# Two layers of a four-branch trunk: attention by pairs of heads, with ten gate products and four kinds of smaller jobs placed between its pieces

**Profile.** The page is one execution under the profiler, slowest core; times in us unless marked ns, Lnnn a source line. Parts: engine busy times, 40 slices in busy tenths (PEclk is TensorE's granted clock), DMA queues, the critical chain, the costliest instruction groups (busy, mean ns, idle before and its releaser), DMA issues.

```text
span 2836.3 us, 31983 instructions
## 1 busy us (share of the span) xinstructions
PE 2557.8 (90%) x13412; PEld 1813.2 (64%) x13412; DVE 966.0 (34%) x2140; ACT 470.4 (17%) x819; POOL 256.8 (9%) x204
## 2 busy tenths in 40 slices
PE   7899988999999886999589989889999989599993
PEld 6676665655555465888477757656555555488882
DVE  0364334634444221111214643354444441211113
ACT  1221113410000031111022211143000000311112
POOL 0021112500000001000100111143000000100001
PEclk9899998999999977999769999999999999699997
DMA  6271000022322106999741000100233221289993
GB/s 246 87 217 44 30 30 23 1 89 89 119 110 84 74 30 256 366 365 369 275 158 45 31 31 30 41 13 31 75 119 119 92 102 48 90 310 367 363 356 135
DMA packets 88734, 386.95 MB, mean 136 GB/s; under 512 B 7184, under 2 KB 35216, under 8 KB 53392
## 3 DMA queue, kind: packets, MB, share of 16 engines
q1 hardware_dynamic: 64640, 298.86, 29.6%
q10 hardware_dynamic: 18192, 65.07, 5.7%
q0 software_dynamic: 5760, 20.97, 2.0%
HBM read 331.40 MB, written 53.48 MB: 136 GB/s over the span
## 4 chain that ended last, share of the span: by engine, by line
PE 86%; DVE 4%; POOL 3%; ACT 3%; DMA 2%; issue 1%; ACTq 0%; POOLq 0%; DVEq 0%
PE ps L603 31%; PE ps L709 13%; PE ps L636 7%; PE ps L649 6%; PE ps L717 6%; PE ps L630 3%; PE ps L771 2%; PE ps L743 2%; PE ps L856 2%; PE ps L595 2%; PE ps L701 2%; PE ps L840 2%; PE ps L829 2%; ACT h_sb L937 1%; POOL scr_sb L1607 1%
## 5 line engine op out<-in xcount | busy, mean ns | idle before, releaser
L603 PE MATMUL ps<-h_sb,ring_sb 128*128 128x128 f32 (+1 forms) x2176 | 599.4, 434 | 0.0
L603 PEld LDWEIGHTS ps<-h_sb,ring_sb 128*128 128x128 f32 x2176 | 333.8, 191 | 260.5 <-issue 260.4
L709 PEld LDWEIGHTS ps<-scr_sb,ring_sb 128*128 128x128 f32 x3200 | 373.9, 194 | 25.2 <-issue 25.2
L709 PE MATMUL ps<-scr_sb,ring_sb 128*128 128x128 f32 x3200 | 378.5, 277 | 2.4 <-ACT scr_sb L976 2.4
L649 PE MATMUL ps<-ring_sb,h_sb 128*128 128x256 f32 (+1 forms) x960 | 207.8, 376 | 34.8 <-ACT h_sb L937 20.2
L649 PEld LDWEIGHTS ps<-ring_sb,h_sb 128*128 128x128 f32 x960 | 176.4, 200 | 68.8 <-ACT h_sb L937 20.4
L636 PE MATMUL ps<-h_sb,ring_sb 128*128 128x320 f32 x704 | 203.1, 443 | 12.8 <-DVE fm_sb L1189 12.8
L636 PEld LDWEIGHTS ps<-h_sb,ring_sb 128*128 128x128 f32 x704 | 134.2, 193 | 77.0 <-DVE fm_sb L1189 14.5
L717 PE MATMUL ps<-ring_sb,scr_sb 128*128 128x512 f32 x400 | 179.6, 592 | 0.0
L1362 DVE COPY_PREDICATED scr_sb<-msk_sb,ps 128x128 f32<-128x128 uint8 x280 | 94.9, 339 | 187.1 <-PE ps L773 178.4
L969 ACT ACTIVATE scr_sb<-ps 128x640 f32<-128x640 f32 x64 | 45.0, 703 | 668.2 <-PE ps L603 668.2
(11 more groups left out here) (204 smaller groups left out, 2656.9 us busy)
## 6 DMA issues: line engine op xcount, KB each, us to landing
ring_sb<-ws SPq DMA_DIRECT2D x238, 1024.0 KB, 7.6
scr_sb<-sorted_rows ACTq DMA_DIRECT2D x50, 512.0 KB, 9.3
y_sorted<-fm_sb ACTq DMA_DIRECT2D x50, 512.0 KB, 9.4
mixb_sb<-ws SPq DMA_DIRECT2D x16, 1024.0 KB, 4.8
scr_sb<-ws SPq DMA_DIRECT2D x16, 1024.0 KB, 4.9
sorted_rows<-cst_sb SPq DMA_DIRECT2D x1, 12800.0 KB, 49.0
lpa_sb<-lpa ACTq DMA_DIRECT2D x2, 2562.0 KB, 9.8
x_sb<-xT ACTq DMA_DIRECT2D x1, 2560.0 KB, 19.5
```

Of the source, the lines that this page charges most:

```text
L603: mm = pe.matmul(dst[:, lo:hi_], w(k), src(k, lo, hi_), start=(k == 0), stop=(k == n_k - 1))
L709: mm = pe.matmul(dst[:, ft * P:(ft + 1) * P], w[:, k, :], hb[:, b % 2, k, :], start=(k == 0), stop=(k == KT - 1))
```

**Old kernel.**

| | us |
|---|---|
| median of 3 runs (lowest, highest) | 2838.75 (2838.72, 2840.56) |
| the profiled execution, its own time | 2838.08 |
| its span, first to last instruction | 2836.3 |
| DVE, ACT, POOL busy | 966.0, 470.4, 256.8 |
| mean granted clock of TensorE | 0.929 |

**Computes.**

```
h = rmsnorm(x) * (1 + sc1) + sh1        # adaLN: m = silu(c) @ w_ada, six chunks
parts = h @ w_in                        # hq hi hff hfb hog | naq nak nav | mu mv | sq sk sv | gates
A = gated linear recurrence, both directions, then a norm of each head, times silu(hog)
B = neighbourhood attention ("na"): 4 heads, latent queries on 512 latent + 128 context keys, bias
C = mu * (ws @ rmsnorm(mv) + b)         # chunked MLP mixing over the tokens of a chunk
D = windowed attention ("swa"): 4 query heads, 2 key heads, rotary, 256 or 384 latent + 128 context keys, sink
x = x + g1 * (sum_n sigmoid(gates_n) * (branch_n @ w_branch_n)) @ w_out
x = x + g2 * moe(rmsnorm(x) ...)        # 16 experts, top-2
```

**Change tried.**

- Attention works on pairs of heads: 20 units (branch, pair, tile). The two heads' score products lie on rows 0 to 63 and 64 to 127 of PE and go to banks 0-1 and 2-3; the value products lie on columns 0 to 63 and 64 to 127 and go to one bank. Transposes of both go to banks 4 to 6. DVE, ACT's copy and POOL handle both heads in one instruction (POOL's changes from a multiplication by a per-partition scalar to one by a broadcast operand); the exponential stays one for each head. One buffer of scores where there were two, two of probabilities where there were three, one of transposes where there were two. PE's order is s(step+1), pv(step-1), job, t(step), job.
- 34 jobs stand at those two places, all through slot 3 (bank 7): four sq halves, four mixing and four norm jobs in turn, two rotations, and the first ten gates (d, n) = (0,0) to (2,1) in 320-token halves ("pregate"), kept raw in the space of the recurrence's inputs; ACT makes their sigmoids after attention.
- The recurrence has 35 groups; its last five steps have one filled slot each. In `queries` DVE waits for POOL after the spread of the queries, not before.
- The head norm is inside attention: squares after step -1, silu of hog after step 0, logarithm and exponential at step 4, DVE's part after step 5.
- In merge the first ten pairs are `proj` alone; the sixteen modulation sums follow pairs 10 to 29.

```diff
-ATT_UNITS = [(b, h, i) for b in ("na", "swa") for h in range(HEADS) for i in range(TILES)]
+ATT_UNITS = [(b, p, i) for b in ("na", "swa") for p in range(2) for i in range(TILES)]
+NAT = len(ATT_UNITS)
+ATT_STEPS = range(-1, NAT + 1)
+ROW_OF = {(0, 0): 0, (1, 0): 1, (2, 0): 2, (0, 1): 3, (0, 2): 4, (0, 3): 5, (1, 1): 6, (1, 2): 7, (1, 3): 8, (2, 1): 9}
...
+MERGE = [(d, n) for d in range(KT) for n in range(NB)]
+SUM_AFTER = [len(ROW_OF) + k * (len(MERGE) - len(ROW_OF) - 1) // N_DVE_ADA for k in range(N_DVE_ADA)]
...
-        fill += [[Job("mlp", (a, i0, i1), (), True) for i0, i1 in ((0, 3), (3, TILES))] for a in range(2)]
...
-        fill += [[j] for j in fm_halves("sq", SQ)] + [[Job("rope", SQ + a, (), True) for a in range(2)]]
...
+        places = list(range(10)) + [2 * k + w for k in range(5, NK) for w in (0, 1) if w == 0 or k < 15]
...
-        add("hgrn_out", [Job("onorm", a) for a in range(2)])
+        sq = fm_halves("sq", SQ, LAST)
+        mlp = [Job("mlp", (a, i0, i1), (), LAST) for a in range(2) for i0, i1 in ((0, 3), (3, TILES))]
+        onorm = [Job("onorm", cols, (), LAST) for cols in ((0, 0, 512), (1, 0, 512), (0, 512, T), (1, 512, T))]
+        rope = [Job("rope", SQ + a, (), LAST) for a in range(2)]
+        gates = []
+        for d, n in MERGE[:len(ROW_OF)]:
+            u = take((l, "in", COL["gates"] + n * D + d * P))
+            gates += [Job("pregate", (d, n, lo, lo + HALF), u, LAST) for lo in (0, HALF)]
+        fill = [sq[0], sq[1], sq[2], sq[3], mlp[0], onorm[0], mlp[1], onorm[1], mlp[2], onorm[2], mlp[3], onorm[3],
+                rope[0], rope[1]] + gates
+        places = [(step, w) for step in ATT_STEPS for w in (0, 1) if step <= NAT - 1 and (w == 0 or step <= 11)]
...
+            if at - 1 in SUM_AFTER:
+                merge += made["S", SUM_AFTER.index(at - 1)]
...
+                    for e in range(2):
+                        at = HD * e
+                        mm = pe.matmul(banks(2 * e, 2)[:, 0:hi_ - lo], fm[at:at + HD, q, i * P:(i + 1) * P],
+                                       fm[at:at + HD, k, lo:hi_], start=True, stop=True)
...
                     pe.wait_ge(att_p.sem, att_p.at(l, u + 1))
                     if u >= 1:
                         pe.wait_ge(att_t_out.sem, att_t_out.at(l, u))
+                        pe.wait_ge(att_o_out.sem, att_o_out.at(l, u))
...
+                    for k in range(0, n, P):
+                        for e in range(2):
+                            at, hd = HD * e, head_of(b, p, e) if b == "na" else e
+                            cols = slice(hd * HD, (hd + 1) * HD)
+                            w = cv[:, cols] if lo + k >= hi_ else v[:, (lo + k) // P, cols]
+                            mm = pe.matmul(ps[at:at + HD, 6, 256:256 + P], w, pts[:, e * n + k:e * n + k + P],
+                                           start=(k == 0), stop=(k + P == n))
...
+                for step in ATT_STEPS:
+                    if step + 1 < NAT:
+                        s(step + 1)
+                    if step >= 1:
+                        pv(step - 1)
+                    for j in PARTS[l]["at_att"][step, 0]:
+                        run_job(l, j)
                     if 0 <= step < NAT:
                         t(step)
+                    for j in PARTS[l]["at_att"][step, 1]:
+                        run_job(l, j)
...
+                    if step == 4:
+                        for n in last_of([j for j in PARTS[l]["att"] if j.kind == "onorm"]):
+                            act.wait_ge(*out_of(n))
+                        act.activation(ors, ors, ACT.Ln, bias=eps[:, 0:1], scale=1.0 / HD).then_inc(*own.step())
+                        act.wait_ge(*own.last)
+                        act.activation(ors, ors, ACT.Exp, scale=-0.5).then_inc(ors_ready.sem, 1)
...
-                    dve.wait_ge(ke_ready.sem, ke_ready.at(l, k + 1))
...
                     dve.tensor_tensor(qz[:, a, :, :], fm[:, HQ + a, i * P:(i + 1) * P].unsqueeze(1).to_broadcast([P, 2, P]),
                                       c("block", 2, HD)[:, :, 0:1].to_broadcast([P, 2, P]), ALU.mult).then_inc(*own.step())
+                    dve.wait_ge(ke_ready.sem, ke_ready.at(l, k + 1))
...
-                    pool.tensor_scalar(sbs[:, u % 3, 0:n], sbs[:, u % 3, 0:n], rinv[:, u % 3:u % 3 + 1], None,
-                                       ALU.mult).then_inc(att_p.sem, 1)
+                    pool.tensor_tensor(sbs[u % 2][:, :, 0:n], sbs[u % 2][:, :, 0:n],
+                                       rinv[:, u % 2, :].unsqueeze(2).to_broadcast([P, 2, n]), ALU.mult).then_inc(att_p.sem, 1)
```

More of the change, by code:

```diff
@@ L103, in add, with ada @@
                 j.n = len(jobs)
[L104 to L107, removed]
+                j.slot = j.slots[sum(k.slots == j.slots for k in jobs) % len(j.slots)]
+                same = [k.n for k in jobs if k.slot == j.slot]
+                j.index, j.before = len(same), same[-1] if same else None
                 jobs.append(j)
             part[name] = made
-        def ada(i, half=False):
-            return [Job("ada", i, take((l, "ada", 2 * i), (l, "ada", 2 * i + 1)), half)]
+        def ada(i, slots=(0, 1)):
+            return [Job("ada", i, take((l, "ada", 2 * i), (l, "ada", 2 * i + 1)), slots)]
         def fm(name, dst):
@@ new lines, in make_plan @@
+        fill += [[Job("rope", SK, (), HALVES), Job("tm", ("sv", LT, TILES, P), [u[1]], HALVES)]]
+        fill += [[Job("tm", ("sv", 0, LT, P), [u[1]], HALVES)]]
+        part["at_step"] = {at: [] for at in range(2 * NK)}
+        places = list(range(10)) + [2 * k + w for k in range(5, NK) for w in (0, 1) if w == 0 or k < 15]
+        for at, group in zip(places, fill, strict=True):
+            part["at_step"][at] = group
+        add("mix_in", sum(fill, []))
+        sq = fm_halves("sq", SQ, LAST)
@@ L152, in make_plan @@
+        part["at_att"] = {(step, w): [] for step in ATT_STEPS for w in (0, 1)}
+        places = [(step, w) for step in ATT_STEPS for w in (0, 1) if step <= NAT - 1 and (w == 0 or step <= 11)]
+        for at, j in zip(places, fill, strict=True):
+            part["at_att"][at] = [j]
+        add("att", fill)
         made = {}
@@ L154, in make_plan @@
             if kind == "S":
[L155 removed]
+                made[kind, at] = ada(FIRST_DVE_ADA + at, HALVES)
             else:
@@ L160, in make_plan @@
         merge = []
[L161 to L165, removed]
+        for at, (d, n) in enumerate(MERGE):
+            if (d, n) not in ROW_OF:
+                merge += [Job("gate", (d, n), made["gate", d, n])]
             merge += [Job("proj", (d, n), made["branch", d])]
-        merge += made["S", N_DVE_ADA - 1]
+            if at - 1 in SUM_AFTER:
+                merge += made["S", SUM_AFTER.index(at - 1)]
         add("merge", merge)
@@ new lines, in attention @@
+                    for j in PARTS[l]["at_att"][step, 0]:
+                        run_job(l, j)
+                    u = step + 1
+                    if u < NAT:
+                        dve.wait_ge(att_exp.sem, att_exp.at(l, u + 1))
+                        if u >= 2:
+                            dve.wait_ge(att_p.sem, att_p.at(l, u - 1))
+                        dve.reciprocal(rinv[:, u % 2, :], sums[:, u % 2, :]).then_inc(*own.tell(att_rinv, att_rinv.at(l, u + 1)))
+                    for j in PARTS[l]["at_att"][step, 1]:
+                        run_job(l, j)
```

261 lines of the change are left out of this document (137 added, 124 removed).

**Effect.** The kernel now needs 5.5% less time.

The changed kernel takes **2682.86 us** (median of 4 runs, 2678.97 to 2688.91), the kernel before beside it 2839.65 (2838.72 to 2840.80): a ratio of 0.945, with a 95% interval of 0.9431 to 0.9468. The forecast was 2675.0, in a range of 2652 to 2737. The profiled execution of the changed kernel was the longest of the four, 2688.91 us with a span of 2687.1; against the profiled one of before, 2838.08, that is 149.2 us less.

What follows compares the result with a forecast made beforehand. PE, busy nine tenths of the span, was taken as the bound. Per layer 133.0 + 184 + 276.4 + 69.2 = 662.6 us, together 163.7 us gained: 2838.1 to 2674.4, 2675 against the median; range 2652 to 2737.

Steps and rivals of the forecast that it cites:

- Overlap of the pairs: Attention: a head pair's products overlap fully; a neighbourhood pair takes scores 1.29 us, values 1.24, transposes 1.24.
- The step from 64 columns to 512: Attention scores: row-split overlap seen at 64 moving columns in the recurrence was assumed at 512, which no row showed.
- Rival A: Attention: pairs do not overlap, 62 us more in all, kernel 2737 us; chance 0.17, in part or whole.
- PE's own work in attention: Attention: PE work of 169.9 us per layer, from the pairs' products plus the jobs in the gaps.
- rival B: Attention steps 1 to 6: some 40 us per layer at clock 0.5, 20 us lost a layer, 2715 us; chance 0.17.
- Idle time in attention: Attention: light steps 1 to 5 add 14 us to PE's own work, giving a stage of 184 us.
- The price taken for POOL's new form: Attention softmax: POOL's product for a pair, 1280 elements, takes 2.9 us, at most 3.8.
- Recurrence: Steps 9 to 19: 80.9 us for steps 9 to 14, 52.1 for 15 to 19; attention starts after 133.0 us.
- Merge and output: After attention: merge 276.4 us and output projection 69.2 us per layer.
- the stall's price: End of merge: PE's 9.01 us wait for DVE at the sixteenth modulation sum goes, leaving 1.9 us for DVE's last operations.
- Rivals C and D: Attention: C, whole stage at 1.2 GHz, 3015 us, chance 0.03; D, heavy halves expose waits, about 2838 us, chance 0.03.
- The sum: Touched stretch: 662.6 us for each layer, gains 86.4 and 77.3, together 163.7 us.

Runs made afterwards that it cites:

- e10_fenced: Changed kernel with all first-head matmuls before the second head's and a one-column full-array product between the heads: 2764.43 us (ratio 0.9733).
- e6_mixed: Changed kernel with gaps filled by sq halves first, then a gate half and a light job per step, head norm parts at steps 10 and 11: 2655.06 us.
- e11: The changed kernel unaltered, run once more beside other variants on the same chip: 2684.06 us (ratio 0.9448).
- e2: Kernel before the change with only its sixteen modulation sums moved ahead, the last to pair 29: 2815.70 us (ratio 0.9911).
- e3: Changed kernel with the last of the sixteen modulation sums put back behind the last pair: 2701.28 us (ratio 0.95).
- e1: Changed kernel with all matmuls of the first head issued before all of the second, same instructions and waits: 2693.64 us (ratio 0.9474).
- e7: Changed kernel with DVE's copy of the last values ahead of the maximum of the next scores: 2681.04 us (ratio 0.9449).
- e4_wait_first: Changed kernel with DVE's wait for POOL put back ahead of the spread of the queries: 2686.13 us (ratio 0.9474).
- e5_gates_in_merge: Changed kernel with the ten early gates back in merge, light jobs still in attention, modulation sums spread over all of merge: 2734.67 us (ratio 0.963).

**Why the prediction was right, point by point.**

**Overlap of the pairs.** Right: scores 1.28 us for 1.29 forecast, values 1.14 for 1.24. The step from 64 columns to 512 held. Rival A priced the case without it at 62 us, and e10_fenced, with fences on top, lost 80.

**PE's own work in attention.** Forecast 169.9 us. In e6_mixed, at full clock throughout, it is 170.1. In the kernel after it is 173.2: this term was off, and what it left out is the clock. The profile has the clock at its lower level from 455.13 to 458.55 and from 468.79 to 472.20, 6.8 us in which PE was busy throughout; at full clock this work would have taken 3.4 us less. It is rival B on a small scale. B was priced as 40 us at the lower level and 20 us of loss a layer; the light part came to 0.93 over 49.8 us. I gave the two cases separate chances; they mixed. B also rested on a wrong reading: between 475 and 573.7 of before PE's longest gap is 0.74 us and not 1.5, while the gaps in front of the transposes of the light part are 1.6 to 2.0 us, so that stretch said nothing about them. Whether the transposes have a part in it no run shows. e6_mixed has the same transposes without those gaps, but also a gate half beside each group of them, and its clock stayed at 1.00.

**Idle time in attention.** Forecast 14 us, measured 187.9 - 173.2 = 14.7. The number flatters the forecast, since the slower clock filled some of the gaps: in layer 0 of e11, where the clock fell once, PE was busy for 171.7 us and idle for 15.3, and the stage took 187.0. The second fall thus cost 0.9 us. If the first cost as much, the stage would take 186.1 us at full clock, with some 16 us of idle time; this is an estimate, as no layer of this kernel shows it. The transposes wait for DVE's copy, as foreseen (1.57 us above). The price taken for POOL's new form, 2.9 us, was 0.6 us too dear: it is 2.32. Nothing followed from it in the steps that PE bounds. In step 5 of attention it was used up by an effect that I had not priced (the rotation product, below).

**Recurrence.** Forecast 9.9, 10.5, 10.5, 9.9 and 11.3 us for steps 15 to 19. Where the clock held they are 9.78, 10.29, 10.29, 9.78 and 11.08. In the profiled run steps 16 and 19 took 11.97 and 14.30, and this is the whole 4.0 us of this stretch's miss. The step that failed is that these steps were costed from rows at full clock without asking whether it would be granted. Steps 9 and 10 and 18 of before had shown it at 0.75 and 0.81, and I had used that only against attention. But in those stretches PE stood still for 4.6 to 7.3 us at a time, and in step 15 here for 1.0: no row of before showed that so little idle time could be followed by a fall.

**Merge and output.** 276.4 and 69.2 against 276.5 (with the 0.5 us ahead of it) and 69.5. e2 and e3 show the stall's price from both sides.

**Rivals C and D.** The clock was 0.98 over the stage, and PE's idle time 15 us: neither happened. From 475.94 on, with a heavy half in each gap, the clock was 1.00.

**The sum.** In both profiled runs the touched stretch gained 147.2 us for 163.7 forecast, and the rest of the kernel 2.0 for none. The miss of 16.5 us is 8.3 a layer: 4.0 in the recurrence, by the clock; 3.9 in attention, of which the clock's two falls take some 1.8 by the estimate above, and waits for DVE, POOL and ACT the rest; 0.1 in merge and 0.3 in the projection. The median run is 6 us shorter than the profiled one, so the time itself was missed by 7.9, which is in part luck. No run takes the mixing jobs back into the recurrence, the head norm back ahead of attention, or the heads' shared instructions on DVE and POOL apart; what these moves gave is read from the windows alone.

What stays open is why the clock falls in step 16 in one layer and not in the other of the same execution (e1, e7 and e10). In the kernel after and in e4_wait_first (layer 0) step 15 ahead of it has the same 8.76 us of PE work, in 9.78 and in 10.29 us. The clock fell behind the former. But e5_gates_in_merge kept it behind 9.78 too, and in e4's other layer it fell behind 10.29.

**What to carry to other kernels.**

Two products that each fill half of the rows or half of the columns cost as much as one, at 512 moving columns too: here 25 to 36 us a layer, as much as the place of the ten gates. Work moved under a chain of waits should be spread so that every link has a heavy piece over it: the same ten gates gained 12 us a layer more when they stood in every step from the first on than when steps 1 to 5 had light jobs alone. Price each light stretch at both levels of the clock: in the recurrence a step with 1.0 us of idle time was mostly followed by steps that the lower level made 1.7 and 3.2 us longer.

**What the runs showed of the hardware that I had not expected.**

**PE does not keep matmuls on separate rows or columns in the order of the program.** In e1_no_overlap the second head's 512-column matmuls started 0.4 to 0.96 us before the first head's context-key ones, which precede them. The Trainium skill (TensorE: Matmul & The Clock Gate, Part 3) calls matmuls strictly first in, first out, by start and by end. By that rule e1 would have come out near the 2741 us expected, and it took 2693.64. The measurement decides: on free rows and columns they overtook, and in e10_fenced the full-array product between them kept them apart.

**DVE and POOL exclude each other on some operations.** DVE's rotation product (two operands in SBUF) takes 0.68 us, but 2.02 when it starts while POOL multiplies. Timeline of DVE and POOL, kernel after:

```profile
458.75 2.02 DVE L1242 TENSOR_TENSOR fm_sb<-fm_sb,cst_sb 128x512 f32<-128x512 f32 x1 [0.92 <-PE ps L695]
...
457.91 2.32 POOL L1688 TENSOR_TENSOR scr_sb<-scr_sb,rinv_sb 128x1280 f32<-128x1280 f32 x1 [4.99 <-DVE rinv_sb L1549]
```

POOL ends at 460.23, and DVE 0.54 us after. In e7_copy_early DVE was 0.02 us ahead; it kept its 0.69 us and POOL's product took 2.84:

```profile
453.49 0.69 DVE L1242 TENSOR_TENSOR fm_sb<-fm_sb,cst_sb 128x512 f32<-128x512 f32 x1
...
453.51 2.84 POOL L1691 TENSOR_TENSOR scr_sb<-scr_sb,rinv_sb 128x1280 f32<-128x1280 f32 x1 [4.99 <-DVE rinv_sb L1552]
```

Whichever comes second waits. In the attention of e6_mixed both rotation products started while POOL multiplied, and they took 1.17 and 1.28 us. The bias additions, which have one operand in PSUM, keep their 1.23 us in the midst of a product of POOL (451.41, with POOL at work from 450.60 to 452.92). The Trainium skill (SBUF — State Buffer, Summary: rules for kernel authors) states just this for DVE operations with two SBUF inputs; I had not applied it to the rotation. The trace agrees.

**POOL's product by a broadcast operand is cheaper for each element than by a per-partition scalar:** 2318 ns for 1280 elements, 1893 for 1024 and 1465 for 768, against 1883 for 640 with the per-partition scalar. One instruction for two heads thus saves 1.45 us a pair. I had put the new form for 1280 elements at 2.9 us, and at most 3.8.
